# Order of expert weight loads, halves of the down product and new homes for small tiles in a one-core transformer layer

### What does this kernel compute?

```python
def reference(x, p, ...):
    h = rms_norm(x, attn_norm)
    qa, ka, va, qb, kb, vb = jnp.split(h @ w_in, SPLITS, axis=-1)
    ...
    mix = concatenate([rms_norm(o_a, swa_out_norm), rms_norm(o_b, moba_out_norm)], axis=-1)
    x = x + mix @ w_out
    hf = rms_norm(x, ffn_norm).reshape(B * S, D)
    x = x + hier_moe(hf, ...).reshape(B, S, D)
    gate = jax.nn.sigmoid(rms_norm(x, ple_norm) @ w_ple_gate)
    x = x + gate * rms_norm(p @ w_ple_proj, ple_out_norm)

def hier_moe(h, ...):          # group by argmax, then the two best experts of the group
    ...
    def run_block(args):
        xb, e = args
        return (jax.nn.silu(xb @ w_g[e]) * (xb @ w_u[e])) @ w_d[e]
    ...
    return zeros.at[tok].add(out_buf[dest] * wflat[order][:, None])
```

### What does the change do?

Five things change. From the fifth turn (pair 10 on), the loads of a pair are issued in order of use, 0 to 11; before it the order stays 5 to 11, then 0 to 4. The down product runs both column halves over the first half of the contraction, then over the second, so slots 8 and 9 are released before 10 and 11 are asked for. The weight of p's projection, the second tile's hT, kT, v, gB and the attention's sums share one new tile, so odd slots 5 and 7 wait only for the out projection and the first tile's logits. The transposes of p and all of its products run inside pair 0. The first gather runs tile by tile, the first tile's part ahead of the second tile's routing. Beside these, the sums of squares for the second tile's norm go partly to TensorE, and a few small steps of the softmax are reordered.

```diff
+        w_pp = low_space[:, :].rearrange("p (k n) -> p k n", k=KP)
+        hT = [qn_space[:, 0, :], low_space[:, 0:1024]]
+        p_sb = wo_space[:, 6144:6656].rearrange("p (j c) -> p j c", j=NT)
...
@@ sync: first odd pair
             sp.wait_ge(m_ready, 8)
             sp.dma_start(place(9, True), expert_slot(1, 9)).then_inc(landed(9, True), 16)
+            sp.wait_ge(logit_mm, 1)
+            sp.dma_start(ht_place, expert_slot(1, 7)).then_inc(landed(7, True), 16)
             sp.wait_ge(pt_mm, 12)
             sp.dma_start(place(10, True), expert_slot(1, 10)).then_inc(landed(10, True), 16)
             sp.wait_ge(proj_mm, 6)
-            sp.dma_start(w_pp, t["w_ple_proj"][0].rearrange("(k p) n -> p k n", p=P)).then_inc(wpp_in, 16)
+            sp.dma_start(w_out_place, expert_slot(1, 5)).then_inc(landed(5, True), 16)
...
+            sp.wait_ge(proj_mm, 8)
+            sp.dma_start(p_sb, p.rearrange("(j p) c -> p j c", p=P)).then_inc(p_in, 16)
             sp.wait_ge(logit_mm, 2)
-            sp.dma_start(ht_place, expert_slot(1, 7)).then_inc(landed(7, True), 16)
+            sp.dma_start(w_pp, t["w_ple_proj"][0].rearrange("(k p) n -> p k n", p=P)).then_inc(wpp_in, 16)
...
-            sp.wait_ge(pp_mm, 5)
-            sp.dma_start(w_pp_place, expert_slot(1, 5)).then_inc(landed(5, True), 16)
-            with sp.Fori(0, PAIRS // 2 - 2) as turn:
+            with sp.Fori(0, LEAD_TURNS) as turn:
                 pair_loads(turn * 2 + 2, turn * 2 + 2, False)
                 pair_loads(turn * 2 + 3, turn * 2 + 3, True)
-            pair_loads(PAIRS - 2, PAIRS - 2, False)
-            pair_loads(PAIRS - 1, PAIRS - 1, True, (5, 6, 7, *range(TWICE[0]), 8, 9, 10, 11))
+            with sp.Fori(LEAD_TURNS, PAIRS // 2 - 1) as turn:
+                pair_loads(turn * 2 + 2, turn * 2 + 2, False, range(RING))
+                pair_loads(turn * 2 + 3, turn * 2 + 3, True, range(RING))
@@ tensor: down
-                w = [[weights(odd, turn, i, 2, half, e) for e in range(2)] for half in range(2)]
-                for n in range(2):
-                    for m in range(MF):
-                        for e in range(2):
...
+                for half in range(2):
+                    w = [weights(odd, turn, i, 2, half, e) for e in range(2)]
+                    for n in range(2):
+                        for m in range(2 * half, 2 * half + 2):
+                            for e in range(2):
+                                mm = pe.matmul(bank[e * SLOTS:(e + 1) * SLOTS, 6 + n, :],
...
+                        if half == 1 and n == 0:
+                            mm.then_inc(y0_mm, 1)
@@ tensor: routing and pair 0
-            pe.wait_ge(wpp_in, 16)
-            pe.wait_ge(pp_out, 1)
-            project_p(0, 0)
+            pe.wait_ge(sel0_ready, 1)
+            pe.wait_ge(h_ready, 2)
+            pe.wait_ge(ht_ready, 4)
+            gather_first(0, 0)
+            gather_first(0, 1)
...
+            pe.wait_ge(sel_ready, 1)
+            pe.wait_ge(h_ready, 4)
+            gather_first(1, 0)
+            gather_first(1, 1)
...
                 if previous is None:
-                    pe.wait_ge(pp_out, 2)
-                    for j, n in PP_ORDER[1:]:
-                        project_p(j, n)
+                    pe.wait_ge(wpp_in, 16)
+                    pe.wait_ge(pp_out, 1)
+                    for j in range(NT):
+                        for n in range(2):
+                            project_p(j, n)
```

More of the change, by code:

```diff
@@ L71, in build_program @@
     TWICE = range(5, RING)
+    LEAD_TURNS = 4
     SLOT = 2048
@@ L105, in build_program @@
         v_head = qn_space[0:8, 0, 0:2 * TOEP].rearrange("p (g m) -> p g m", g=2)
-        hT = qn_space
         qh_space = sb("qh_space", [P, 2, 1024])
@@ L110, in build_program @@
         o_sq = [qh_space[:, j, :].rearrange("p (g i t) -> p g i t", g=2, i=4) for j in range(NT)]
-        o_sum = qn_space[:, 1, 0:2 * P].rearrange("p (g t) -> p g t", g=2)
         h = qh_space
@@ L114, in build_program @@
         h_place = qh_space[:, :, :].rearrange("p a c -> p (a c)")
[L115 to L120, removed]
+        low_space = sb("low_space", [P, 2048])
+        kT = low_space[:, 0:512].rearrange("p (g t) -> p g t", g=2)
@@ L121, in build_program @@
+        v_sb = low_space[:, 512:1024].rearrange("p (j g c) -> p j g c", j=NT, g=2)
+        hT = [qn_space[:, 0, :], low_space[:, 0:1024]]
+        o_sum = low_space[:, 1024:1024 + 2 * P].rearrange("p (g t) -> p g t", g=2)
+        w_pp = low_space[:, :].rearrange("p (k n) -> p k n", k=KP)
+        gB = low_space[:, 1024:2048]
         xs = sb("xs", [P, NT, D])
-        gB = sb("gB", [P, D])
-        w_pp_place = wo_space[:, 0:2048]
-        w_pp = w_pp_place.rearrange("p (k n) -> p k n", k=KP)
+        w_out_place = wo_space[:, 0:2048]
@@ L127, in build_program @@
         swT = wo_space[:, 2048:2304]
[L128 to L137, removed]
@@ L138, in build_program @@
-        x_slots = wo_space[:, 6656:7680]
-        junk = wo_space[:, 7680:8192]
+        key = wo_space[:, 2304:2560].rearrange("p (j r e) -> p j r e", j=NT, r=ROUNDS_MAX)
+        sel = wo_space[:, 2560:2816].rearrange("p (j e s) -> p j e s", j=NT, e=2)
+        selw = wo_space[:, 2816:3072].rearrange("p (j e s) -> p j e s", j=NT, e=2)
+        silu = wo_space[:, 3072:3584]
+        junk = wo_space[:, 3584:4096]
+        act = wo_space[:, 4096:4608]
+        actT = wo_space[:, 4608:5120].rearrange("p (m s) -> p m s", m=MF)
@@ L142, in build_program @@
+        xTe = wo_space[:, 5120:6144].rearrange("p (k s) -> p k s", k=KD)
+        y_sb = wo_space[:, 6144:7168]
+        p_sb = wo_space[:, 6144:6656].rearrange("p (j c) -> p j c", j=NT)
+        pT = wo_space[:, 6656:7168].rearrange("p (k t) -> p k t", k=KP)
+        x_slots = wo_space[:, 7168:8192]
         xfT = ring[:, 0, :].rearrange("p (j k t) -> p j k t", j=NT, k=KD)
@@ L215, in build_program @@
             "h_out", "row_mm", "row_ready", "rows_clear", "rows_asked", "rows_in"))
+        sel0_ready = sem("sel0_ready")
         sel_ready, selw_ready, gather_mm, xte_ready = (sem(n) for n in (
@@ L243, in place @@
             if s < 8:
-                return (w_pp_place, h_place, ht_place)[s - TWICE[0]]
+                return (w_out_place, h_place, ht_place)[s - TWICE[0]]
             return pg_space[:, (s - 8) * SLOT:(s - 7) * SLOT]
@@ L274, in build_program @@
         GATE = [(0, 0, 512, 6), (0, 512, 512, 7), (1, 0, 512, 1), (1, 512, 256, 5), (1, 768, 256, 2)]
-        PP_BANKS = [(5, 6), (7, 5)]
-        PP_ORDER = [(0, 0), (1, 1), (0, 1), (1, 0)]
+        PP_BANKS = [(5, 1), (6, 7)]
         XF_BANKS = [(2, 0), (3, 4)]
@@ L295, in _ @@
                 sp.dma_start(ring[:, s, :], expert_slot(0, s)).then_inc(slot_in[s], 16)
-            sp.dma_start(gB[:, :], t["ple_out_norm"].partition_broadcast(P).rearrange("q a c -> q (a c)")).then_inc(ple_in, 16)
             sp.wait_ge(qkv_mm, 2)
@@ L302, in _ @@
             sp.dma_start(place(8, True), expert_slot(1, 8)).then_inc(landed(8, True), 16)
-            sp.wait_ge(s_mm, 8)
-            sp.dma_start(p_sb, p.rearrange("(j p) c -> p j c", p=P)).then_inc(p_in, 16)
             sp.wait_ge(m_ready, 8)
             sp.dma_start(place(9, True), expert_slot(1, 9)).then_inc(landed(9, True), 16)
+            sp.wait_ge(logit_mm, 1)
+            sp.dma_start(ht_place, expert_slot(1, 7)).then_inc(landed(7, True), 16)
             sp.wait_ge(pt_mm, 12)
@@ L576, in o_sums @@
             def o_sums(j):
-                pe.wait_ge(osum_ready, 2 * j + 2)
-                for g in range(2):
+                pe.wait_ge(osum_ready, 2 + j)
+                pe.wait_ge(oss_ready, 2 * j + 2)
+                for g in range(2 - j):
                     mm = pe.matmul(bank[:, 7, g:g + 1], o_sum[:, g, :], ones[:, 0:1], start=True, stop=True)
+                for i in range(4 * j):
+                    mm = pe.matmul(bank[:, 7, 1:2], o_sq[j][:, 1, i, :], ones[:, 0:1], start=(i == 0), stop=(i == 3))
                 mm.then_inc(oss_mm, 1)
@@ L589, in out_projection, with x1_transposes, logits @@
                 mm.then_inc(proj_mm, 1)
[L591 to L602, removed]
+            def x1_transposes(j, b):
+                pe.wait_ge(x1_ready, 4 * j + 2 + b + 1)
+                if j:
+                    pe.wait_ge(ht_ready, b + 1)
+                for k in range(4):
+                    mm = pe.transpose(bank[:, H_BANKS[b], k * P:(k + 1) * P],
+                                      xs[:, j, (4 * b + k) * P:(4 * b + k + 1) * P], ident[:, :])
+                mm.then_inc(ht_mm, 1)
+            def logits(j):
                 pe.wait_ge(wr_scaled, 1)
@@ L607, in logits @@
                         pe.wait_ge(ht_ready, 2 * j + k // 4 + 1)
-                    mm = pe.matmul(bank[:, 3 + j, 0:G + E], hT[:, j, k * P:(k + 1) * P], w_r[:, k, :],
+                    mm = pe.matmul(bank[:, 3 + j, 0:G + E], hT[j][:, k * P:(k + 1) * P], w_r[:, k, :],
                                    start=(k == 0), stop=(k == KD - 1))
```

(134 more changed lines are left out.)

### What does the profiler show before the change?

How to read it: one execution, slowest core, us unless ns; L and a number is a source line. 1 busy time by engine, 2 the same in 40 slices (tenths; PEclk the granted TensorE clock), 3 DMA queues, 4 the chain that set the end, 5 groups by cost and what they waited for, 6 DMA issues and landing times.

```text
span 636.0 us, 7296 instructions
## 1 busy us (share of the span) xinstructions
PE 591.6 (93%) x2492; PEld 242.3 (38%) x2492; DVE 152.2 (24%) x345; ACT 130.4 (21%) x351; POOL 88.1 (14%) x81
## 2 busy tenths in 40 slices
PE   7999799899999999899989898989898989899997
PEld 4454364534343333333333232323332333233445
DVE  1064853621321212111212111111111121111322
ACT  2038354424022020202021110202020202020131
POOL 4024421010211010101010111101010101002200
PEclk9999998999999999999999999989998999899999
DMA  9899946488999999999999999999999999998001
GB/s 332 282 264 384 419 153 191 161 307 342 420 421 419 421 421 420 421 420 422 420 421 420 422 421 421 420 421 420 421 420 422 421 420 422 410 414 352 6 16 50
DMA packets 37612, 225.50 MB, mean 355 GB/s; under 512 B 5513, under 2 KB 8145, under 8 KB 13020
## 3 DMA queue, kind: packets, MB, share of 16 engines
q1 hardware_dynamic: 32416, 218.90, 85.0%
q10 hardware_dynamic: 2812, 4.34, 2.2%
q0 software_dynamic: 2368, 2.06, 1.2%
HBM read 229.15 MB, written 2.12 MB: 364 GB/s over the span
## 4 chain that ended last, share of the span: by engine, by line
PE 49%; DMA 41%; DVE 4%; ACT 2%; issue 2%; SPq 1%; POOL 0%; DVEq 0%; ACTq 0%; POOLq 0%
DMA ring<-in_w_exp_gate 40%; PE bank L749 20%; PE bank L762 7%; PE bank L500 5%; PE bank L865 4%; PE bank L789 4%; PE bank L587 2%; DVE pg_space L1225 1%; PE bank L545 1%; DMA ring<-in_w_in 1%; PE bank L684 1%; ACT pg_space L945 1%; DVE mx L1231 1%; PE bank L559 1%; PE bank L570 1%
## 5 line engine op out<-in xcount | busy, mean ns | idle before, releaser
L749 PE MATMUL bank<-ring,wo_space 128*64 128x512 f32 x832 | 208.3, 612 | 25.5 <-DMA ring<-in_w_exp_gate 25.5
L749 PEld LDWEIGHTS bank<-ring,wo_space 128*64 128x64 f32 x832 | 63.9, 140 | 163.4 <-issue 163.3
L789 PE MATMUL bank<-wo_space 128*128 128x512 f32 x128 | 66.9, 628 | 0.0
L1419 DVE TENSOR_TENSOR xs<-xs,bank 128x512 f32<-128x512 f32 x64 | 43.9, 687 | 80.7 <-PE bank L789 80.7
L762 PE MATMUL bank<-ring,wo_space 128*64 128x512 f32 x256 | 56.7, 595 | 0.7 <-issue 0.7
L762 PE MATMUL bank<-pg_space,wo_space 128*64 128x512 f32 x256 | 56.7, 595 | 0.1
L1059 ACT ACTIVATE wo_space<-bank 128x512 f32<-128x512 f32 x16 | 9.6, 597 | 222.3 <-PE bank L749 222.3
L453 POOL TENSOR_TENSOR wo_space<-zero 128x1024 f32<-128x1024 f32 x15 | 28.3, 1884 | 192.4 <-PE bank L734 183.1
L500 PE MATMUL bank<-ring,xo_space 128*128 128x512 f32 x96 | 43.7, 605 | 0.4 <-DMA ring<-in_w_in 0.4
L1423 DVE COPY wo_space<-bank 128x512 f32<-128x512 f32 x16 | 11.1, 691 | 134.1 <-PE bank L762 134.1
L457 POOL DMA_INDIRECT wo_space<-h_rows,token_row x15 | 15.8, 1053 | 170.7 <-DVE token_row L1430 170.7
(11 more groups left out here) (179 smaller groups left out, 465.0 us busy)
## 6 DMA issues: line engine op xcount, KB each, us to landing
ring<-in_w_exp_gate SPq DMA_DIRECT2D x64, 1024.0 KB, 23.2
ring<-in_w_exp_up SPq DMA_DIRECT2D x40, 1024.0 KB, 23.6
ring<-in_w_exp_down SPq DMA_DIRECT2D x32, 1024.0 KB, 22.3
pg_space<-in_w_exp_down SPq DMA_DIRECT2D x32, 1024.0 KB, 21.9
qn_space<-in_w_exp_up SPq DMA_DIRECT2D x8, 1024.0 KB, 26.4
qh_space<-in_w_exp_up SPq DMA_DIRECT2D x8, 1024.0 KB, 24.5
wo_space<-in_w_exp_up SPq DMA_DIRECT2D x8, 1024.0 KB, 24.6
ring<-in_w_in SPq DMA_DIRECT2D x8, 768.0 KB, 11.8
```

What stands on the lines that cost most here:

```text
L749: mm = pe.matmul(bank[e * SLOTS:(e + 1) * SLOTS, 2 + part, :], xTe[:, 4 * half + k, e * SLOTS:(e + 1) * SLOTS], w[e][:, k, :], start=(half ...
L789: pe.matmul(bank[:, 4 * j + n, :], swT[:, j * P:(j + 1) * P], y_sb[:, n * 512:(n + 1) * 512], start=True, stop=True).then_inc(mix_mm, 1)
L1419: V.tensor_tensor(xn, xn, bank[:, 4 * j + n, :], ALU.add).then_inc(mix_added, 1)
```

### What were the times without the change?

| what | value |
|---|---|
| median of 3 executions | 643.95 us (636.74 to 644.74) |
| the profiled execution | 637.76 us, span 636.0 us |
| TensorE busy | 591.6 us (93%) |
| weight loads of TensorE (overlap) | 242.3 us (38%) |
| VectorE / ScalarE / GpSimd busy | 152.2 / 130.4 / 88.1 us |
| DMA | 225.50 MB, mean 355 GB/s |
| gate and up products on ring slots (L749) | 208.3 us busy, 612 ns each, 25.5 us idle before them behind expert weights |

### Faster or slower?

New time over old: 0.9677, so faster.

The changed kernel takes 620.09 us (median of 4 executions, 618.72 to 621.11) against 644.26 us of the kernel before (636.74 to 644.74). The ratio is 0.9677, 95% interval 0.9624 to 0.973; that is 20.8 us of 644.26 us, where the medians lie 24.2 us apart. The executions of the kernel before spread over 8 us. The profiled execution took 621.11 us, with a span of 619.3 us.

What follows compares the result with a forecast made beforehand. The prediction took the kernel as bound by its DMA transfers from 158 us on, at 421 GB/s. It summed 636 - 18 - 6 + 4 = 616 us of span and kept 617 us, range 606 to 629.

Steps and rivals of the forecast that it cites:

- 636 us of span: Whole kernel before: the span from which the forecast's gains and costs were counted.
- 18 us gained at the end: Last pairs: slots in order of use let TensorE follow them, mixes ending at 584 us instead of 602.
- an earlier start of the stage that transfers bound: Start: earlier odd slots, no wait for p's products and down halves begin the saturated stretch about 6 us earlier.
- a thin queue where the order changes: At the change of load order: a thin DMA queue costs 2 us.
- waiting for the final gate's weight: At the end: the 4.2 MB weight lands just as needed, costing about 2 us.
- land near 576 us: End of the expert loads: last slot's landing, from 411 and 196 GB/s after 543 us, less 4.2 MB.
- 4 us of products and 3.6 us of mixes: Behind the last slot: the work left for TensorE, hence an end at 584 us.
- nothing would wait for p's products any more: Load queue at the start: its 8.4 us wait for p's products goes away, part of the 6 us.
- down slots come free 4 us sooner: Start: the down product by halves frees its first slots some 4 us sooner, part of the 6 us.
- The forecast's way to a slower kernel: Last six pairs: slots 0 to 4 wait and starve DMA 12.5 us each, giving about 690 us; slower 0.03.
- executions up to 1% longer: Whole kernel: executions up to 1% longer, or a larger start gain, were why 617 us was kept over 616.

Runs made afterwards that it cites:

- the changes at the start alone: Changed kernel with load order and column halves of the down product both as before, other changes kept: 634.94 us, ratio 0.992 to the kernel before.

### Why was the prediction right, and where its terms were off?

The forecast was 617 us in 606 to 629, surely faster; the time is 620.09 us. The direction and the main mechanism were right. It was a sum from 636 us of span: 18 us gained at the end, 6 us by an earlier start of the stage that transfers bound, less 2 us of a thin queue where the order changes and 2 us of waiting for the final gate's weight. Between the traces of 636.0 and 619.3 us the gain was 16.7 us, not 20: both gains were put too large and both costs too. These errors partly cancelled, and the base hid a further gain, so the nearness of the number is in part luck.

**The main cause: the order of use lets TensorE finish behind the last slot.** Before, the gate slots of a pair landed last, so TensorE lagged by a whole pair's load (12 slots of 1 MB): its last wait for weights ended at 542.97 us, the last slot landed at 580.7 us, and 21.3 us of work lay behind that, up to the end of the last mixes (the products that add a pair's outputs to the tokens) at 601.97 us. Now the last slot lands at 577.9 us, TensorE waits for it until 578.03 us, and 7.3 us of work follow. With the old order put back, all else kept, the kernel took 632.79 us instead of 620.09 us, so the order is worth 12.7 us of the 24.2 us between the medians (10.6 us by the ratios); in the traces the expert stage, from pair 0's first product to the last mixes, shrinks by 12.05 us (470.97 to 458.92).

**This gain was put too large, 18 us, by the place of the last slot.** The forecast had it land near 576 us before, from the rates after 543 us: 411 GB/s to 572 us and 196 GB/s to 602 us, less 4.2 MB. The trace of before has it at 580.7 us. After that DMA moves only 2.3 MB more (207 GB/s from there to 592 us), so 1.9 MB of the final gate's 4.2 MB had moved ahead of the slot's last bytes, which is 4.5 us at 421 GB/s. The work behind the slot was forecast well: 4 us of products and 3.6 us of mixes, measured 3.65 and 3.63 us. Behind 580.7 us it would have ended at 588.0 us, 14.0 us before 601.97 us. That the mixes ended at 585.32 us, close to the 584 us of this term, is owed to the 2.8 us by which the last slot landed sooner (580.7 to 577.9).

**It needs pairs to catch up in.** TensorE takes 27.2 us for a pair and its loads 30.3 us, so it makes up about 3 us in a pair. With the order of use for the last two pairs only, it never waited for weights after 510.69 us and the expert stage took 467.08 us, 8.2 us longer. With the order changed from pair 10 on, the next wait for weights after the one that ended at 386.57 us ended at 538.25 us: by then TensorE had caught up with the loads, and from there it followed them.

**The down product by halves is part of it.** The changed kernel works both column halves over the first half of the contraction, then over the second. With one column half after the other put back it took 625.22 us, 5.1 us more: 3.4 us since 7.09 us of products instead of 3.65 us wait for the last slot, and 1.7 us since that slot landed later (pair 0 releases its down slots later, and DMA moved 313 instead of 352 GB/s from 143 to 158 us). The forecast counted the first in its 4 us of products.

**The earlier start of the stage that transfers bound was oversized.** It was put at 6 us, on the ground that nothing would wait for p's products any more and that down slots come free 4 us sooner. Measured, pairs got their gate slots 3.3 us sooner in the middle (298.96 to 295.68 us). The step that was mis-sized: the queue's 8.4 us behind p's products became 11.8 us behind pair 0's down product, which had been 5.3 us. Release by halves moved that wait by 1.7 us (13.5 with column halves, 11.8 with the halves), not by 4. A load queue that no longer waits for one release soon stands at the next.

**The thin queue at the change of order cost little** (forecast 2 us). Slices of 359 and 402 GB/s where 421 is usual are bytes for (62 + 19) / 421 of 15.5 us, 3 us. But the last slot landed at 577.9 us with the new order and at 577.4 us with the old one put back, only 0.5 us apart. With the old order put back 2.1 MB of the final gate's weight had moved ahead of that slot's last bytes, with the new one 1.3 MB (143 GB/s from 577.4 to 592 us against 207 GB/s from 577.9 to 592 us): most of what the thin stretch lost was taken from that weight, and the end did not wait for it. The forecast's way to a slower kernel, slots 0 to 4 held back in each of the six pairs and 75 us of starved DMA, did not come: past these two slices DMA is back at 420 to 423 GB/s.

**The wait for the final gate's weight, 2 us, did not come.** From the mixes' end to the end of the span there are 34.0 us both before and after.

**What the prediction did not see: the time lost to the clock at the start.** It took 636 us as its base, the span of an execution at the lower end of the kernel's spread, and allowed for executions up to 1% longer without a cause. In an execution of 643.14 us, TensorE's granted clock was 0.53 from 80 to 85 us and 0.50 from 85 to 90 us, that is its lower level, 1.2 GHz, after TensorE had stood idle for 2.72 us. The same products took 12.4 us instead of 7.45 us on the path to the routing. Between such an execution and the changed one the spans differ by 22.1 us: 7.3 us before pair 0 begins (133.67 to 126.40 us) and 14.8 us in the expert stage. With the changes at the start alone the ratio was 0.992 (0.9889 to 0.995), and pair 0 began at 124.22 us in an execution without that fall, 4.0 us sooner than in the best trace of before, of which 1.7 us are a smaller fall of the clock in that trace. Which of the small changes gives the rest was not tried, and neither was what decides whether the fall lands on the path; in the changed kernel's trace it is there too, but shorter (0.55 and 0.59 from 82 to 86 us).

That the lower level is the resting state, and activity releases it, is stated by the Trainium skill, "TensorE: Matmul & The Clock Gate", section "What's actually happening"; the section also calls the count of slow matmuls variable from run to run. Both agree with the traces as far as they go: the stretch at 0.5 follows an idle time here, though the faster execution had the same 2.72 us of idle time at that place and kept 1.00 behind it; and in the two executions of the same kernel it fell at 80 to 91 us in one and at 98 to 103 us in the other.

### What carries over to other kernels?

- When transfers bound a stage, ask what work lies behind the last transfer, and not only what the bandwidth is. Take the time of that transfer from its landing, not from a mean rate: here the two differed by 4.7 us. Loads in order of use, with the consumer split so that it can start on the first of them, turned 21.3 us of work behind the last slot into 7.4 us at the same 421 GB/s.
- The consumer must have caught up by then. Divide its lag by what it gains in an iteration, and change the order that many iterations ahead; until then the old order may stay, with other slots loaded far ahead.
- A trace is one execution. Where the times of a kernel spread by 1%, find out in which of them the trace lies before it serves as the base of a sum.

### What did the runs show of the hardware?

- The place of the clock's fall moves the time of one and the same kernel by 5.4 us of 640, with nothing else changed: pair 0 at 128.21 or 133.67 us, and an expert stage of 473.76 and 473.69 us.
- In eight traces of kernels that differ in start and halves DMA held 420 to 421 GB/s from 160 to 240 us with 1 MB loads in the old order, and in the changed kernel 421 GB/s from 420 to 570 us with the loads in order of use. The Trainium skill, "DMA: Bandwidth & Descriptors", section "Measured (HBM→SBUF, 128 partitions, SWDGE, issued from GpSimd)", has 425 GB/s for its 16 MB load; the traces agree within 1.2%, though these loads are issued from SyncE.
- A fall of the clock came also late in the expert stage: the last down product of the kernel with the order alone ran at 0.81 and took 8.79 us instead of 7.09 us, after 2.03 us in which TensorE had waited for the last slot. With the down product by columns in the changed kernel the same wait was 1.75 us and the clock stayed at 1.00 (7.09 us); in the changed kernel the wait was 0.30 us. So few cases don't show which wait brings the clock down.
- The last bytes of the queue come slowly: in the kernel before, DMA moved 401 GB/s from 583 to 584 us, 229 from 585 to 586, 119 from 587 to 588 and 25 from 589 to 590 us, as the four loads of the final gate's weight landed, the last at 590.7 us.
